# Shares of the difference units: from VectorE to GpSimd

**Trace summary.** One profiled execution on the slowest core, in us unless ns is written; L12 is line 12 of the kernel. 1 busy time (PEld: TensorE's weight loads), 2 busy tenths in 40 slices (PEclk: granted clock), 3 DMA queues, 4 the chain that ended last, 5 costly groups with the idle time before them and its releaser, 6 DMA issues.

```text
span 1520.5 us, 19069 instructions
## 1 busy us (share of the span) xinstructions
PE 1493.6 (98%) x7182; PEld 1245.2 (82%) x7182; DVE 1255.1 (83%) x1544; ACT 1041.4 (68%) x1362; POOL 98.1 (6%) x173
## 2 busy tenths in 40 slices
PE   8999999999999999999999999999999999999996
PEld 7878888888887888888888888888888888888885
DVE  6597656555658899998999899999999899999995
ACT  6565544444456477887887777788787788778774
POOL 5331000000323100000000000000000000000000
PEclk9999999999998999999999999999999999999999
DMA  7511655453351179999999999999999999999992
GB/s 283 202 56 56 241 189 199 171 212 127 125 202 57 57 282 384 387 363 364 351 362 364 359 363 363 365 363 377 342 370 362 365 367 365 362 371 375 363 371 107
DMA packets 181823, 431.11 MB, mean 284 GB/s; under 512 B 3937, under 2 KB 10465, under 8 KB 181729
## 3 DMA queue, kind: packets, MB, share of 16 engines
q1 hardware_dynamic: 180576, 427.48, 76.7%
q10 hardware_dynamic: 1152, 2.37, 0.5%
HBM read 428.79 MB, written 1.05 MB: 283 GB/s over the span
## 4 chain that ended last, share of the span: by engine, by line
PE 95%; DVE 2%; ACT 1%; issue 1%; DMA 0%; POOL 0%; POOLq 0%; ACTq 0%; SPq 0%; DVEq 0%
PE pair L903 51%; PE work L903 33%; PE work L875 3%; PE pair L973 2%; PE pair L875 2%; PE work L1047 1%; PE work L890 1%; PE work L1181 1%; DVE arena L1687 0%; PE work L1195 0%; PE work L1196 0%; ACT w_hi L1272 0%; DMA ring<-in_w_in 0%; DVE w_lo L1619 0%; DVE nmax L1718 0%
## 5 line engine op out<-in xcount | busy, mean ns | idle before, releaser
L1619 DVE TENSOR_TENSOR w_lo<-ring,w_hi 128x1024 fp32r<-128x1024 f32 (+3 forms) x810 | 961.6, 1213 | 191.2 <-ACT w_hi L1272 177.3
L1272 ACT ACTIVATE w_hi<-ring 128x1024 fp32r<-128x1024 f32 (+3 forms) x810 | 840.4, 1053 | 310.6 <-PE pair L903 140.3
L903 PE MATMUL pair<-w_hi,hnT_hi 128*128 128x512 f32 x672 | 265.1, 394 | 1.7 <-DVE hnT_lo L1986 0.9
L903 PE MATMUL pair<-w_hi,hnT_lo 128*128 128x512 f32 x672 | 262.0, 390 | 0.0
L903 PE MATMUL pair<-w_lo,hnT_hi 128*128 128x512 f32 x672 | 261.5, 389 | 0.0
L903 PE MATMUL work<-w_hi,hidT_hi 128*128 128x512 f32 x552 | 215.5, 390 | 2.6 <-DVE hidT_lo L1920 1.4
L903 PE MATMUL work<-w_lo,hidT_hi 128*128 128x512 f32 x552 | 214.9, 389 | 0.0
L903 PE MATMUL work<-w_hi,hidT_lo 128*128 128x512 f32 x552 | 214.8, 389 | 0.0
L903 PE MATMUL pair<-w_hi,xU_hi 128*128 128x512 f32 x448 | 177.1, 395 | 0.0
L903 PE MATMUL pair<-w_hi,xU_lo 128*128 128x512 f32 x448 | 174.8, 390 | 0.0
L903 PE MATMUL pair<-w_lo,xU_hi 128*128 128x512 f32 x448 | 174.3, 389 | 0.0
(11 more groups left out here) (225 smaller groups left out, 1389.7 us busy)
## 6 DMA issues: line engine op xcount, KB each, us to landing
ring<-in_moe_w_gate SPq DMA_DIRECT2D x56, 2048.0 KB, 9.6
ring<-in_moe_w_up SPq DMA_DIRECT2D x56, 2048.0 KB, 9.9
ring<-in_moe_w_down SPq DMA_DIRECT2D x56, 2048.0 KB, 9.5
ring<-in_dense_w_gate SPq DMA_DIRECT2D x7, 2048.0 KB, 7.5
ring<-in_dense_w_up SPq DMA_DIRECT2D x7, 2048.0 KB, 7.5
ring<-in_dense_w_down SPq DMA_DIRECT2D x7, 2048.0 KB, 7.8
ring<-in_w_in SPq DMA_DIRECT2D x4, 2048.0 KB, 8.5
ring<-in_w_out SPq DMA_DIRECT2D x4, 2048.0 KB, 10.0
```

The source lines that it names most:

```text
L903: mm = pe.matmul(b, lhs[x_part][k + kk], w[w_part][:, kk, :], start=(first and kk == 0 and i == 0), stop=(last and kk == 1 and i == 2))
L1272: return act.activation(o, i, ACT.Copy)
L1619: dve.tensor_tensor(lo, raw, hi.bitcast(F32), ALU.subtract).then_inc(lo_done, 1)
```

**Old kernel.**

| what | value |
|---|---|
| median of three runs | 1522.43 us |
| span of the profiled execution | 1520.5 us |
| TensorE (PE) busy | 1493.6 us, 98% |
| VectorE (DVE) busy | 1255.1 us, 83% |
| ScalarE (ACT) busy | 1041.4 us, 68% |
| GpSimd (POOL) busy | 98.1 us, 6% |
| chain of waits by engine | PE 95%, DVE 2%, ACT 1%, issue 1% |
| granted clock, mean | 0.992 |

**Reference program.**

```
logits = einsum('bqhcd,bshcd->bhcqs', qb, k) * DIFF_QK_DIM ** -0.5
p = masked_softmax(logits, mask)
a = p[:, :, 0] - lam * p[:, :, 1]
return einsum('bhqs,bshd->bqhd', a, v)
```

**Modification.** GpSimd now works out what VectorE did in two small instructions. For each diff unit it waits for `exp_done`, computes both inverse sums with the power into `nmax`, waits for the end of that and (always the same count) for `lam_ready`, and computes the share with a two-scalar product into `lsum` column 1. VectorE waits for `shares_ready` instead of `exp_done` and does the pass over the probabilities alone. VectorE no longer waits for the end of its last step of `lam`; a semaphore tells GpSimd.

```
@@ pool
+            def map_shares(layer, n):
+                pool.wait_ge(exp_done, exp_count(layer, n))
+                link(pool.tensor_tensor(nmax[:, n, :], lsum[:, n, :], minus_one[:, :], ALU.pow))
+                pool.wait_ge(lam_ready, DEPTH)
+                pool.tensor_scalar(lsum[:, n, 1:2], lsum[:, n, 0:1], lam[:, layer:layer + 1], nmax[:, n, 1:2],
+                                   ALU.mult, ALU.mult).then_inc(shares_ready, 1)
...
                         if UNITS[layer][item[1]][0] != "diff":
                             invert_sums(layer, item[1])
+                        else:
+                            map_shares(layer, item[1])
@@ vector, lambdas
-                    link(scalar2(lam[:, layer:layer + 1], lam[:, layer:layer + 1], -1.0, -LAM_INIT[layer],
-                                 ALU.mult, ALU.add))
+                    scalar2(lam[:, layer:layer + 1], lam[:, layer:layer + 1], -1.0, -LAM_INIT[layer],
+                            ALU.mult, ALU.add).then_inc(lam_ready, 1)
@@ vector, CB of a diff unit
-                            dve.wait_ge(exp_done, exp_count(layer, n))
+                            dve.wait_ge(shares_ready, SHARED[layer, n])
                             p0, p1 = prob[:, n % 3, 0, 0:nk], prob[:, n % 3, 1, 0:nk]
-                            inverse, share = nmax[:, n, :], lsum[:, n, 1:2]
-                            link(dve.reciprocal(inverse, lsum[:, n, :]))
-                            link(dve.scalar_tensor_tensor(out=share, in0=lsum[:, n, 0:1], scalar=lam[:, layer:layer + 1],
-                                                          in1=inverse[:, 1:2], op0=ALU.mult, op1=ALU.mult))
-                            dve.scalar_tensor_tensor(out=p0, in0=p1, scalar=share, in1=p0,
+                            dve.scalar_tensor_tensor(out=p0, in0=p1, scalar=lsum[:, n, 1:2], in1=p0,
                                                      op0=ALU.mult, op1=ALU.add).then_inc(combined, 1)
```

More of the change, by code:

```diff
@@ L360, in hybrid_block @@
         lam_exp = sem("lam_exp")
+        lam_ready = sem("lam_ready")
         residual_ready = sem("residual_ready")
@@ L378, in hybrid_block @@
         sums_inverted = sem("sums_inverted")
+        shares_ready = sem("shares_ready")
         d_mean = sem("d_mean")
@@ L555, in hybrid_block @@
                                                        if item[0] == "CB" and UNITS[layer][item[1]][0] != "diff")}
+        SHARED = {key: i + 1 for i, key in enumerate((layer, item[1]) for layer in range(DEPTH) for item in ORDER[layer]
+                                                     if item[0] == "CB" and UNITS[layer][item[1]][0] == "diff")}
         ROPES = [[item for item in ORDER[layer] if item[0] == "R"] for layer in range(DEPTH)]
```

**Forecast.** TensorE was taken as the bound, with VectorE's order setting the pace in the two attentions. Delays of 0.6 us in layer 0 and 1.6 in layer 1 made 1522.43 + 2.2 = 1524.6 us, range 1521.0 to 1528.5.

**After the run.** Run time stayed within half a per cent, up by 0.19%.

The changed kernel takes 1524.92 us (median of 15 runs, 1524.52 to 1525.53) against 1522.23 for the kernel before, measured beside it (1521.35 to 1523.17). The ratio is 1.0019, interval 1.0011 to 1.0026: slower, by 2.7 us. The forecast was 1524.6, 2.2 us over the 1522.43 of the kernel before.

The account below looks back on a forecast made before the run.

Parts of the forecast that it names:

- What bounds: TensorE bounds overall, VectorE's order in both attentions; whatever moves there goes to the end; 7 us leaves VectorE.
- Cost of the chain: GpSimd's power, link and product: shares ready 1.2 us after the exponentials (ends 1.1 and 2.0), product taken as 0.30.
- my own rule: Per unit: a lead over 1.2 us lets the combination come up to 0.40 earlier, a lead under it makes it later.
- Layer 0: First attention: the combination of 0/0.0 0.62 us late, and the transpose of 100.85 late by that.
- the sum: Delays of the two layers' attentions added: 0.6 + 1.6 = 2.2 us later.
- Layer 1: Second attention: short leads, then shares of 1/1.0 queued behind D1 and an inversion; +1.6 us reaches TensorE.
- Slow chain: Rival: GpSimd's one-column product costs as in its slower records; +5.8 us, 1528.2; chance 0.13.
- Contention: Rival: GpSimd working beside VectorE's combination costs 0.30 more each, 6 times on the path; +1.8, 1526.4; chance 0.12.
- Hidden: Rival: short leads are made up before TensorE asks, through VectorE's 0.40 saved at long ones; 1522.4; chance 0.15.
- Faster by the clock: Rival: VectorE early at 0/0.0, so TensorE's fall to 1.2 GHz in 100:112 may not come; 3.4 + 0.5, 1518.5; chance 0.10.

Follow-up runs that it names:

- links restored: The changed kernel with VectorE's two links behind the steps of lam put back; 1525.38 us, a single time.
- product twice: The changed kernel with GpSimd making the share product twice, the first into a spare column, with a link; 1529.29 us against 1521.95, ratio 1.0048.
- layer 1 only: The changed kernel with shares on GpSimd in layer 1 alone, layer 0 as before; 1524.08 us against 1521.95, ratio 1.0018.
- inverse sums only: The changed kernel with GpSimd making the inverse sums, VectorE the share product and the combination; 1523.37 us against 1521.8, ratio 1.001.
- layer 0 only: The changed kernel with shares on GpSimd in layer 0 alone, layer 1 as before; 1522.96 us against 1521.95, ratio 1.0007.
- GpSimd's order: The changed kernel with GpSimd taking the shares of layer 1's diff.1.0 ahead of D1 of tile 0; 1523.59 us against 1521.95, ratio 1.0012.
- by lead: The changed kernel with shares on GpSimd for three long-lead units only, VectorE doing the others as before; 1521.2 us against 1521.8, ratio 0.9998.

**Why the prediction was right.**

*What bounds.* Right. The 5.7 us taken from VectorE bought nothing, and what TensorE lost in the two attentions went to the end undiminished (later than before by 2.19 us at 498 and by 2.25 at 1502).

*Cost of the chain.* The product had no row; I took 0.30 between 0.19 and 1.06 and it is 0.341, in all 16. Power, link and product give 0.70+0.10+0.34, the shares come 1.22 us after the exponentials (99.83 to 101.05 at 0/0.0) and the combination starts 1.25 us after them, for 1.2 said. A unit that is queued behind another is ready 1.1 us after it, as said (1.10 at 0/1.1, 1.11 at 1/1.2).

*Layer 0.* Said: combinations late by 0.56, 0.14, 0.25 and then 0.62 at the transpose. Measured raw: 0.41, 0.06, 0.19, 0.72; all of them began 0.19 earlier for the links, which I had costed at nothing, so the code's own are 0.60, 0.25, 0.38 and 0.91 at 0/0.0: each somewhat over what I said. The kernel with the links restored shows them without the subtraction, 0.61, 0.26, 0.39 and 0.93. One reading of mine was against my own rule: 0/1.0 has a lead of 1.00 us in the kernel before, under 1.2, and I let it go as "1 us and more". VectorE waited 0.70 us there (the row at 114.34) and the combination was 0.87 late, but TensorE was busy and didn't wait for it. From its first projection at 35 us to the one at 119 TensorE lost only 0.31.

*Why 0.31.* Here the clock comes in. In every profile TensorE works at 1.2 GHz for a stretch that begins between 98.1 and 101.1 us, 6.8 us long in seven kernels and 10.2 in two. The half-microsecond rows in which it begins, of the kernel before and the changed one (last columns: granted clock, DMA share, GB/s):

```profile
101.00:101.50 0.50, 0.50 (x5) 0.42 (x6) 0.47 (x3) 0.47 (x3) 0.00 (x0) 0.56 0.06 16
```

```profile
100.00:100.50 0.50, 0.00 (x0) 0.00 (x0) 0.30 (x1) 0.16 (x1) 0.50 (x1) 0.85 0.06 16
```

A mean of 0.56 is 0.44 us of the row at half clock, so the stretch begins at 101.06 before, and at 100.35 after, while TensorE is idle (0.00 busy). What of it lies on idle TensorE is not paid. From the transpose behind 0/0.0 to the first matmul of the projection at 119 TensorE is busy without a break in the next four rows. They are of the kernel before, the changed one, the one with the links restored and the one with the product twice:

```profile
100.85:119.13 18.28, 18.28 (x112) 15.32 (x112) 16.81 (x53) 10.37 (x41) 3.04 (x4) 0.81 0.01 1
```

```profile
101.58:119.25 17.67, 17.67 (x112) 14.62 (x112) 15.58 (x47) 9.89 (x38) 7.01 (x12) 0.84 0.00 1
```

```profile
101.79:120.14 18.35, 18.35 (x111) 15.31 (x112) 15.67 (x47) 10.11 (x38) 7.17 (x12) 0.81 0.00 1
```

```profile
103.19:121.68 18.49, 18.49 (x112) 15.45 (x112) 15.75 (x47) 10.22 (x38) 8.22 (x16) 0.80 0.00 1
```

All nine kernels, in us (the last column is how far the stretch reaches behind the transpose's start; 5.6 is 101.58 to 107.18):

| kernel | transpose at | to the projection | of it at 1.2 GHz |
|---|---|---|---|
| product twice | 103.19 | 18.49 | 7.3 |
| links restored | 101.79 | 18.35 | 7.0 |
| before | 100.85 | 18.28 | 6.8 |
| layer 1 only | 100.74 | 18.00 | 6.3 |
| changed | 101.58 | 17.67 | 5.6 |
| inverse sums only | 101.38 | 17.69 | 5.4 |
| layer 0 only | 101.62 | 17.64 | 5.2 |
| GpSimd's order | 101.56 | 17.65 | 4.9 |
| by lead | 100.70 | 17.75 | 4.3 |

Down to 5.6 us each microsecond at 1.2 GHz costs half a microsecond: 18.28 less 17.67 is 0.61, and half of 6.8 less 5.6 is 0.6. Below that nothing more is gained; in the last two TensorE has idle time again (0.10 and 0.41 us), so something else limits it there, and which it is I haven't followed. So the transpose is 0.92 late by the code's own, 0.73 with the links' 0.19 taken off, and the clock gives 0.61 of it back: 0.12 at the projection, 0.31 from the one at 35 us. Against the layer-1 kernel, which has the old code here and nearly the same stretch (it begins at 100.18), the block is 0.6 us longer. That is the 0.6 of the sum, though not by its working: the combination is later than I said, and with the clock's fall at nearly the same time TensorE makes up 0.3 of it. The product made twice adds 0.8 between transpose and projection (18.49 for 17.67), which is its longer stretch. I had the clock only as a rival of 3.9 us. That did not come: VectorE was never early, and both profiles have one stretch of 6.8 us near 100 us and one of 10.2 near 473. The rival also took the fall for a result of TensorE's wait for 0/0.0; in two kernels it came ahead of that wait, at 98.15 (by lead) and 98.58 (links restored).

*Layer 1.* Said: +0.44, 0, +0.60, +1.06 at 1/1.1, then 492.6 for the combination behind D1, +1.6 at the projection. Measured, less the 0.12 with which layer 1 began: 0.57, 0.12, 0.68, 1.21, combination at 492.79, and +2.07. 1/1.2 was 1.60 late, as said. The step that was mis-sized is the last one: I had 1/1.3 start 1.7 late, and it started 2.08 late (496.42 against 494.22, less 0.12). Its maximum stands on VectorE behind the combination of 1/1.0 and started at 493.19, where the kernel before has

```profile
491.13 0.69 DVE L1718 TENSOR_REDUCE nmax<-pair 128x2 f32<-128x512 f32 x1 [0.70 <-PE pair L976]
```

The wait of 0.70 in this row is the cover that the delay of 1/1.0 had; I had counted about 1 us in two pieces. Then the power took 0.93 us instead of 0.70 beside VectorE (the rows at 494.96 and 495.01). The place in the queue is 1.14 of the 2.07, shown by the reordered kernel. That the rest is latency in series is shown in kind by the product made twice, where 0.4 us more in the chain gave 2.17 in this layer.

The clock did not matter up to the sparse units: the reordered kernel had a stretch of 6.8 us at 1.2 GHz, the changed one 10.2, and VectorE's reduction of the first sparse unit began at 486.08 and 486.10 in the two. VectorE's order set the pace, and TensorE's speed was free.

*Rivals.* Slow chain: no, 0.34 in all records. Contention: not 1.8. The power's median is still 702 with one record of 928, which cost 1/1.3 some 0.2 us. In layer 0 the 0.30 that I took off at 0/0.2, whose combination is back to 0.35 without the rotation beside it, came back for the most part at 0/0.1, whose combination took 0.58 beside the rotation that had moved there (90.13). The Trainium skill (GPSIMD Engine Reference, section 8, Key points) says that the two engines contend when VectorE reads two SBUF inputs. These two records agree with it, since the combination and VectorE's product with the layer gains both read two. But it is not every time, and the case that the rival was about shows none of it. The power for the next unit ran beside the combination at 88.96 (from 88.95) and at 492.79 (from 492.71), and the four durations are the usual 0.35, 0.49 and twice 0.70. Hidden: no, TensorE's waits for the combination rose from 4.2 us at 3 places to 5.2 at 5. Faster by the clock: no.

*The number.* The 2.7 us between the medians and 2.25 by one profile each agree within the spread of the runs. That the second is so near to the 2.2 forecast is partly luck: layer 1 came 0.5 over what I gave it, and layer 0, with the links ahead of it, 0.5 under. And 2.7 us is below the 3.0 that I called the least to be told from no change; fifteen runs a side did tell it.

**What to carry to other kernels.**

Taking work from a busy engine pays only where the result is not the next thing that this engine needs. Measure for each instance the lead, from the data's readiness to its use, and compare it with the latency on the other engine: here 1.25 us in place of 0.44. In the kernel before 8 of 16 instances had a longer lead, five of them about 2 us or more; 8 had a shorter one, and VectorE waited for the shares at each of those. Moving three long ones showed a gain in the trace that the medians can't tell from none; moving all 16 lost 2.7 us. And an in-order engine that has been nearly idle (6%) is not a free one: its next item may be a wait for the very engine that is to be helped, as D1 was.

**What was not expected.**

A two-scalar product of one column on GpSimd takes 0.341 us, with 2 ns between its extremes, against 0.192 for the same form with two immediates in the shorter of its two records. The place of the stretch at 1.2 GHz wanders by 2.9 us between kernels whose code is the same around it (101.06 before, 98.15 by lead), and its place and length move the end of layer 0's attention by up to 0.8 us (17.64 to 18.49 in the table), more than the whole of the change did in that layer: a single profile's position is good to some half a microsecond there.
